# Ten of eleven projection tiles of a sparse-attention group computed in pairs by seven block products

**Profile.** How to read it: one execution, slowest core, us unless ns; L and a number is a source line. 1 busy time by engine, 2 the same in 40 slices (tenths; PEclk the granted TensorE clock), 3 DMA queues, 4 the chain that set the end, 5 groups by cost and what they waited for, 6 DMA issues and landing times. The chain is left out here.

```text
span 1702.1 us, 22928 instructions
## 1 busy us (share of the span) xinstructions
PE 1497.7 (88%) x8058; PEld 1168.8 (69%) x8058; DVE 713.2 (42%) x1824; ACT 525.3 (31%) x946; POOL 109.8 (6%) x150
## 2 busy tenths in 40 slices
PE   6989999999997889999999998998774888888497
PEld 3878788888876677787767766876552666666285
DVE  2047666765676101001550452263463454445312
ACT  4234245334423111012332332233342333433102
POOL 0011122112111000000001000000000000000000
PEclk7989999999999999999999998999796999999888
DMA  6065255535433270034015106202304655553111
GB/s 187 4 199 176 76 177 176 150 101 174 153 113 113 77 197 1 26 93 118 26 44 119 50 1 137 64 10 61 88 1 84 142 150 150 160 149 92 61 50 50
DMA packets 141353, 170.20 MB, mean 100 GB/s; under 512 B 46533, under 2 KB 108349, under 8 KB 140941
## 3 DMA queue, kind: packets, MB, share of 16 engines
q1 hardware_dynamic: 129688, 128.60, 27.2%
q0 software_dynamic: 11584, 40.57, 8.7%
HBM read 149.20 MB, written 24.32 MB: 102 GB/s over the span
## 5 line engine op out<-in xcount | busy, mean ns | idle before, releaser
L274 PE MATMUL psum<-arena 128*128 128x260 f32 x1536 | 357.8, 391 | 7.4 <-DMA arena<-in_ssd_w_in 7.4
L274 PEld LDWEIGHTS psum<-arena 128*128 128x128 f32 x1536 | 292.5, 193 | 61.4 <-DMA arena<-in_ssd_w_in 7.8
L1504 PE MATMUL psum<-arena 128*128 128x260 f32 x1408 | 330.5, 391 | 3.2 <-PEq L193 2.4
L1504 PEld LDWEIGHTS psum<-arena 128*128 128x128 f32 x1408 | 265.5, 192 | 59.1 <-issue 14.4
L327 PE MATMUL psum<-arena 128*128 128x128 f32 (+9 forms) x1372 | 204.3, 294 | 101.1 <-DVE arena L1796 24.0
L327 PEld LDWEIGHTS psum<-arena 128*128 128x128 f32 (+9 forms) x1372 | 160.0, 151 | 153.8 <-issue 70.3
L1062 PE MATMUL psum<-arena 128*128 128x260 f32 x656 | 152.5, 397 | 6.7 <-PEq L595 4.8
L1062 PEld LDWEIGHTS psum<-arena 128*128 128x128 f32 x656 | 130.0, 199 | 28.6 <-issue 7.1
L1199 PE MATMUL psum<-arena 128*128 128x252 f32 x512 | 116.5, 386 | 5.3 <-ACT arena L1194 5.3
L1720 ACT ACTIVATE arena<-arena 128x128 f32<-128x128 f32 (+3 forms) x128 | 71.9, 562 | 131.0 <-DVE arena L1813 126.0
L1199 PEld LDWEIGHTS psum<-arena 128*128 128x128 f32 x512 | 98.3, 195 | 19.9 <-issue 4.3
(11 more groups left out here) (263 smaller groups left out, 1587.9 us busy)
## 6 DMA issues: line engine op xcount, KB each, us to landing
arena<-in_cache_kv SPq DMA_DIRECT2D x125, 256.0 KB, 4.6
arena<-in_ssd_w_in SPq DMA_DIRECT2D x16, 1024.0 KB, 5.6
arena<-in_nsa_w_in SPq DMA_DIRECT2D x16, 1024.0 KB, 5.3
arena<-scr_rows POOLq DMA_DIRECT2D x16, 520.0 KB
arena<-in_ssd_w_in SPq DMA_DIRECT2D x16, 512.0 KB
arena<-scr_rows POOLq DMA_DIRECT2D x8, 1024.0 KB, 6.6
arena<-in_state_ssm POOLq DMA_DIRECT2D x16, 512.0 KB, 7.2
out_ssm_sample<-arena POOLq DMA_DIRECT2D x16, 512.0 KB, 7.1
```

The source lines that it names most:

```text
L274: mm = nc.tensor.matmul(psum[:, b + h, 0:HALF], w[:, k, n % 2 * P:(n % 2 + 1) * P], xn[:, k, h * HALF:(h + 1) * HALF], start=(k == 0), sto ...
L1504: mm = nc.tensor.matmul(psum[:, pair + h, 0:HALF], w[:, k, at * P:(at + 1) * P], xn[:, k, h * HALF:(h + 1) * HALF], start=(k == 0), stop=( ...
```

**Starting point.**

| what | value |
| --- | --- |
| time, three runs | median 1717.38 us (1709.99, 1717.38, 1724.42) |
| profiled execution, first to last instruction | 1702.1 us (the page gives no other time for it) |
| TensorE matmuls busy | 1497.7 us, 88% |
| VectorE busy | 713.2 us, 42% |
| ScalarE busy | 525.3 us, 31% |
| GpSimd busy | 109.8 us, 6% |
| mean granted TensorE clock | 0.933 of full speed |

**Task.**

```python
def nsa_layer(x, q_start, past_kv, past_win, norm_w, w_in, pe, w1, w2, w_out, rel_bias):
    g, dh, h = NSA_N_KV, NSA_HEAD_DIM, NSA_N_HEADS            # 4, 64, 16; D_MODEL 1024
    u = rmsnorm(x, norm_w) @ w_in
    cuts = np.cumsum([NSA_WIDTH, 4 * NSA_KV_WIDTH, 2 * NSA_KV_WIDTH, h * N_BRANCH]).tolist()
    q, kv, kvw, gate, z = jnp.split(u, cuts, axis=-1)
    ...
    o = nsa_mix(q, q_start, kv_full, kvw_all, kw_pos0, pe, w1, w2, rel_bias)   # three softmax branches
    mixed = jnp.einsum('btchd,bthc->bthd', o * jax.nn.silu(z), gate)
    y = x + mixed.reshape(bsz, t, NSA_WIDTH).astype(x.dtype) @ w_out
    return y, kv, kvw_all
```

**Change tried.** Tiles are taken in pairs (256 outputs). The weight block of a pair, the input and the output are each cut in two by two: 512 by 512 inputs, 128 by 128 outputs, 260 by 260 columns. Seven products of four matmuls (Strassen's scheme in Winograd's form) replace eight. GpSimd forms four sums of weight blocks for each pair; VectorE forms four sums of input blocks once, before the first group, in the room of the residual, which is stored to memory and loaded again before the output projection. Each product is half a PSUM bank; ScalarE copies two results of a pair out and VectorE adds five. The window tile is computed as before. The SiLU of the last z pair is now a second pass.

```diff
+    xn4 = xn.rearrange("p (z k) (h t) -> p z h k t", z=2, h=2)
+    xc = arena.block[:, xT_at:xT_at + 4 * 4 * HALF].rearrange("p (c k t) -> p c k t", c=4, k=4)
     def gates_dve(dve):
+        dve.wait_ge(st_x, 16 * KT)
+        nc.vector.tensor_tensor(xc[:, 0], xn4[:, 0, 1], xn4[:, 0, 0], ALU.subtract).then_inc(combined, 1)
+        nc.vector.tensor_tensor(xc[:, 2], xn4[:, 1, 1], xn4[:, 0, 1], ALU.subtract).then_inc(combined, 1)
+        dve.wait_ge(combined, 1)
+        nc.vector.tensor_tensor(xc[:, 1], xn4[:, 1, 1], xc[:, 0], ALU.subtract).then_inc(combined, 1)
+        dve.wait_ge(combined, 3)
+        nc.vector.tensor_tensor(xc[:, 3], xn4[:, 1, 0], xc[:, 1], ALU.subtract).then_inc(combined, 1)
+        dve.wait_ge(combined, 4)
...
+        for n in range(KT):
+            sp.wait_ge(added, n + 1)
+            sp.dma_start(scr_x[:, n, :], xT[:, n, :]).then_inc(st_x, 16)
...
+    sum_rows = mixed[:, 6:8].rearrange("p k t -> p (k t)")
+    w_sums = [room.rearrange("p (k n) -> p k n", k=4) for room in (sum_rows[:, 0:512], sum_rows[:, 512:1024], take(512))]
...
+    PAIRS = ((slot_a, ld_a, 32, 16, qraw), (slot_b, ld_b, 80, 64, kvraw[:, 0:2]), (slot_a, ld_a, 32, 32, zraw2[:, 2:4]),
+             (slot_b, ld_b, 80, 80, zraw2[:, 0:2]), (slot_d, ld_d, 16, 16, zs2[:, 4:6]))
...
+    PIECES = (((1, 4), (1, 5)), ((1, 6),), ((None, 0),), ((None, 1),), ((2, 0), (2, 1)), ((2, 2), (2, 3)), ((2, 4), (2, 5)),
+              ((2, 6), (3, 0)), ((3, 1), (3, 2)), ((3, 3), (3, 4)), ((3, 5),), ((3, 6),))
...
+            def weight_sums(g, p, first=False):
+                _slot, s, per, v, _dst = PAIRS[p]
+                pool.wait_ge(s, g * per + v)
+                if not first:
+                    pool.wait_ge(m_full.sem, m_full.at(g, 7 * p - 1))
+                nc.gpsimd.tensor_tensor(w_sums[0], w_block(p, 0, 1), w_block(p, 1, 1), ALU.add).then_inc(s_sum.sem, 1)
+                pool.wait_ge(s_sum.sem, s_sum.at(g, 4 * p + 1))
+                nc.gpsimd.tensor_tensor(w_sums[1], w_sums[0], w_block(p, 0, 0), ALU.subtract).then_inc(s_sum.sem, 1)
+                nc.gpsimd.tensor_tensor(w_block(p, 0, 1), w_block(p, 0, 0), w_block(p, 0, 1), ALU.subtract).then_inc(s_sum.sem, 1)
+                pool.wait_ge(s_sum.sem, s_sum.at(g, 4 * p + 2))
+                nc.gpsimd.tensor_tensor(w_sums[2], w_block(p, 1, 0), w_sums[1], ALU.subtract).then_inc(s_sum.sem, 1)
...
-            def project(g, n, first=False, part=None):
...
+            def product(g, p, m):
+                _slot, s, per, v, _dst = PAIRS[p]
+                bank = (p + m) % 2
+                if m == 0:
+                    pe.wait_ge(s, g * per + v)
+                    if p == 2:
+                        pe.wait_ge(w_out.sem, w_out.at(g, 1))
+                    elif p:
+                        pe.wait_ge(c_sum.sem, c_sum.at(g, 5 * p - 1))
+                    elif not (isinstance(g, int) and g == 0):
+                        pe.wait_ge(c_sum.sem, c_sum.at(g, 0))
+                elif m == 1:
+                    if p == 2:
+                        pe.wait_ge(w_out.sem, w_out.at(g, 2))
+                    elif p:
+                        pe.wait_ge(c_sum.sem, c_sum.at(g, 5 * p))
+                    pe.wait_ge(s_sum.sem, s_sum.at(g, 4 * p + 2))
+                elif m == 2:
+                    pe.wait_ge(c_copy.sem, c_copy.at(g, 2 * p + 1))
+                elif m == 3:
+                    pe.wait_ge(c_sum.sem, c_sum.at(g, 5 * p + 1))
+                elif m == 4:
+                    pe.wait_ge(c_copy.sem, c_copy.at(g, 2 * p + 2))
+                    pe.wait_ge(s_sum.sem, s_sum.at(g, 4 * p + 3))
+                elif m == 5:
+                    pe.wait_ge(c_sum.sem, c_sum.at(g, 5 * p + 2))
+                    pe.wait_ge(s_sum.sem, s_sum.at(g, 4 * p + 4))
+                else:
+                    pe.wait_ge(c_sum.sem, c_sum.at(g, 5 * p + 3))
+                w = (w_block(p, 0, 0), w_sums[1], w_block(p, 1, 0), w_sums[0], w_block(p, 0, 1), w_sums[2], w_block(p, 1, 1))[m]
+                x = (xn4[:, 0, 0], xc[:, 1], xn4[:, 1, 0], xc[:, 0], xc[:, 2], xn4[:, 1, 1], xc[:, 3])[m]
+                for k in range(4):
+                    mm = nc.tensor.matmul(half_bank(bank), w[:, k, :], x[:, k, :], start=(k == 0 and m in (0, 1, 3, 4)),
+                                          stop=(k == 3), skip_group_check=m in (2, 5, 6))
+                mm.then_inc(m_full.sem, 1)
+            def window_half(g, h):
+                if h == 0:
+                    pe.wait_ge(ld_c, g * 32 + 32)
+                pe.wait_ge(c_sum.sem, c_sum.at(g, 9 + h))
+                for k in range(KT):
+                    mm = nc.tensor.matmul(half_bank(h), slot_c[:, k, :], xn[:, k, h * HALF:(h + 1) * HALF],
+                                          start=(k == 0), stop=(k == KT - 1))
+                mm.then_inc(w_full.sem, 1)
...
+                def products(p, lo, hi):
+                    if p == 4:
+                        for m in range(lo, hi):
+                            product(i, 4, m)
                     elif more:
-                        project(i + 1, n - 2, part=part)
-                nxt(0)
-                pe.wait_ge(t_out.sem, 8 if first else t_out.at(i, 5))
+                        for m in range(lo, hi):
+                            product(i + 1, p, m)
+                products(4, 0, 4)
...
-                        at = pieces.index(k)
-                        nxt(5 + at // 2, at % 2)
+                        for p, m in PIECES[pieces.index(k)]:
+                            if p is None:
+                                window_half(i + 1, m)
+                            else:
+                                product(i + 1, p, m)
...
+            def copy(g, p, j):
+                act.wait_ge(m_full.sem, m_full.at(g, 7 * p + 2 * j + 1))
+                nc.scalar.activation(c_block(p, 0, 1 - j), half_bank(p % 2), ACT.Copy).then_inc(c_copy.sem, 1)
...
+            def block_sum(g, p, j):
+                dve.wait_ge(m_full.sem, m_full.at(g, 7 * p + (2, 4, 5, 6, 7)[j]))
+                if j == 0:
+                    dve.wait_ge(c_copy.sem, c_copy.at(g, 2 * p + 1))
+                else:
+                    dve.wait_ge(c_sum.sem, c_sum.at(g, 5 * p + j))
+                out = (c_block(p, 1, 0), c_block(p, 1, 1), c_block(p, 1, 1), c_block(p, 0, 1), c_block(p, 1, 0))[j]
+                term = (c_block(p, 0, 1), c_block(p, 1, 0), c_block(p, 1, 1), c_block(p, 1, 0), c_block(p, 1, 0))[j]
+                bank = (p + (1, 1, 0, 1, 0)[j]) % 2
+                nc.vector.tensor_tensor(out, half_bank(bank), term, ALU.add).then_inc(c_sum.sem, 1)
...
+                block_sums(4, 0, 5)
+                block_sums(0, 0, 2)
...
+                    if more and k in pieces:
+                        for p, m in PIECES[pieces.index(k)]:
+                            if p is not None and m not in (0, 2):
+                                block_sum(i + 1, p, (1, 3, 4, 5, 6).index(m))
...
+            sp.dma_start(xT, scr_x).then_inc(ld_res, 16)
...
```

More of the change, by code:

```diff
@@ L1050, in _ @@
                 if "sync" in extra:
-                    extra["sync"](sp)
+                    extra["sync"](sp, added)
             @block.tensor
@@ L1454, in _, with turn @@
         def _(pool):
-            def turn(i, first=False):
-                pool.wait_ge(t_out.sem, t_out.at(i, 5))
+            def weight_sums(g, p, first=False):
[9 more added lines that the diff above has]
+                nc.gpsimd.tensor_tensor(w_sums[2], w_block(p, 1, 0), w_sums[1], ALU.subtract).then_inc(s_sum.sem, 1)
+            def turn(i, more=True, first=False):
+                pool.wait_ge(c_sum.sem, c_sum.at(i, 10))
+                pool.wait_ge(w_out.sem, w_out.at(i, 2))
                 if not first:
@@ L1478, in turn @@
                 ins.then_inc(cap_done.sem, 1)
-            turn(0, True)
-            with pool.Fori(1, G) as i:
+                if more:
+                    for p in range(1, NP):
+                        weight_sums(i + 1, p)
+            for p in range(NP):
+                weight_sums(0, p, p == 0)
+            turn(0, first=True)
+            with pool.Fori(1, G - 1) as i:
                 turn(i)
+            turn(G - 1, more=False)
             pool.wait_ge(cap_done.sem, G)
@@ L1550, in turn @@
                 mm.then_inc(hid_full.sem, 1)
-                nxt(1, 0)
+                products(4, 4, 5)
                 pe.wait_ge(hraw_out.sem, hraw_out.at(i, 1))
@@ L1567, in turn @@
                 mm.then_inc(cb_full.sem, 1)
-                nxt(2)
+                products(0, 0, 4)
                 pe.wait_ge(q_ready.sem, q_ready.at(i, 1))
@@ L1577, in turn @@
                 mm.then_inc(sc_full.sem, 1)
-                nxt(3)
+                products(0, 4, 7)
                 pe.wait_ge(pcn_done.sem, pcn_done.at(i, 1))
@@ L1585, in turn @@
                 mm.then_inc(pct_full.sem, 1)
-                nxt(4)
+                products(1, 0, 4)
                 pe.wait_ge(pct_out.sem, pct_out.at(i, 2))
```

(31 more changed lines are left out.)

90 lines of the change are left out of this document (54 added, 36 removed).

**Predicted.** TensorE was taken to bound the attention stage: 37.6 us removed, less 5 (loop ends), 9 (waits), 2.5 (input sums) and 1 (start), gives 20 us and 1697 us, range 1680 to 1716.

**Outcome.** Change in run time: -1.0%.

The kernel after the change took 1698.81 us (median of six runs, 1696.32 to 1702.44), the one before 1716.24 us (six runs, 1709.99 to 1724.42): ratio 0.9899, 95% interval 0.9868 to 0.9930. That is 17.4 us less, and 1698.81 us against the 1697 us predicted. The profiled executions differ by 7.0 us only (spans 1702.1 and 1695.1 us): that of before was one of its fastest, and the parts outside the attention stage differ between executions, so the stages are compared.

The account below looks back on a forecast made before the run.

Parts of the forecast that it names:

- The main cause: TensorE's projections: seven products for eight in five pairs remove 80 matmuls over four groups, 37.6 us off the pace-setting engine.
- Waits for copies and sums: Products wait for copies and sums queued in order behind softmax work on ScalarE and VectorE: 3 us a turn, 9 us.
- the feared case: Each of 140 products waits 0.4 us for the sum or copy ahead: 56 us added, 1736 us; slower by over 1%: 0.16.
- The start: Before the first products, GpSimd's weight sums, about 0.91 us each, four to a pair: perhaps 1 us lost.
- Input sums: Four sums of 1040 elements at 1.24 us between normalised input and first product, half hidden behind the gates: 2.5 us.
- The floor at a loop's end: Last four steps of a turn lose 8 matmuls, reaching the softmax floor; with four output sums, 5 us off for three turns.
- the residual's round trip: The residual's store to memory and load back was said to lie off the path; no term was taken off for it.

Follow-up runs that it names:

- the transfers in order: Kernel after the change with early duplications: group 0's strips loaded before the opening, each turn's strips first, next group's weights after key duplications; 1679.83 us, ratio to before 0.9793.

**Why the time came out as predicted, and which terms were wrong.**

The time fell by 17.4 us (1716.24 to 1698.81 us, ratio 0.9899, 0.9868 to 0.9930), and 1697 us was predicted. The main cause is the one named: TensorE sets the pace where most of the products stand, and seven products for eight take 80 matmuls from it; its projection time fell from 330.5 to 294.7 us. The prediction expected 17.5 us of the 37.6 us so removed not to reach the end. In the traces the attention stage, from the last norm multiplications before the first projection to the last group's last branch sum, went from 619.0 to 601.6 us: 20.2 us did not reach the end. But this loss lay elsewhere than the terms said.

- **Waits for copies and sums, put at 9 us: 2 us at most.** In the opening, up to group 0's attention loop, the first 144 matmuls took 66.31 us where 160 took 72.77 us, without a gap, and TensorE waits 0.3 us in all for VectorE's sums ahead of its products. The first three parts of a loop keep 0.7 us of the 3.8 us removed there, and 0.5 us of this went away when GpSimd formed no weight sums. With every output sum formed twice, 43 us more on VectorE, the stage grew by 3.2 us. This also settles the feared case, 0.4 us at each of 140 products. The next product covers the sum: four matmuls take 1.9 us, a sum 0.43 us.
- **The start, put at 1 us for the weight sums: 10.9 us, by a mechanism that was overlooked.** This is the largest loss. GpSimd works in order, and it also issues group 0's key duplications, copies that TensorE needs next. Before, these went out at 730.9 us, in the shadow of the projections; after, they stood behind the sums of all five pairs, to 761.4 us. TensorE then waited 7.08 us, and what followed ran slower: the next 64 instructions took 6.55 us, not 3.71, and the granted clock from 770 to 780 us was 0.50, the lower level of 1.2 GHz, where it had been 1.00. Another 1.5 us is a wait for the compressed branch's softmax: VectorE's multiplication there took 1.46 us beside GpSimd's sums, 0.68 us without them. Issued after the third pair, the duplications no longer held TensorE up and the opening fell from 135.5 to 131.6 us, but then the bias strips held it up for 6.9 us, behind the next group's weights. With strips first and weights last the opening fell to 120.2 us (135.9 before the change), and the stage without the last group from 482.2 to 461.8 us. The kernel before gains from that order too (499.4 to 485.8 us).
- **Input sums, put at 2.5 us: nothing.** They end before the gates do; from the last norm multiplications to the first projection it is 14.61 us in both kernels.
- **The floor at a loop's end, put at 5 us: 5.7 us (1.9 us in each of three loops), from steps that were misread and with a second cause.** The prediction let eight matmuls leave the last four steps of a loop and take them from 19.26 us to a floor of 15.24 us. But 19.26 us was the four steps before the last four, which lost four of the eight and fell to 17.53 us. The last four took 17.4 us before, lost four matmuls and stayed at 17.4 to 17.6 us. The softmax chain is one cause: the last group takes 16.0 to 16.2 us there with no product at all. The other is that GpSimd's weight sums hold up VectorE. In these steps a sum of two rows in memory took 1.23 to 1.29 us beside them and 0.69 us alone, and two scalings of 256 columns 0.86 and 0.74 us. With the last pair's sums kept back until the last scaling (the transfers in order, the next group's first pair split otherwise) the row sum took 0.69 us and the last four steps 16.8 us, against 17.6 to 17.8 us with the transfers in order alone. Elsewhere two scalings of 128 columns took 2.21 us beside the sums and 0.60 us alone. With a second product in the last place two scalings of 384 columns took up to 2.52 us, and 0.87 us with the sums kept back; the last four steps, 18.5 to 19.0 us with that product, then took 16.2 to 17.1 us. The Trainium skill, SBUF — State Buffer, section "Who interferes with whom", says that GpSimd and VectorE share one pair of ports, that tensor_scalar can enter a two-port mode that takes it, and that the one that issues second is blocked for the other's whole instruction. By that rule the traces agree: the two scalings of 2.21 us end 0.1 us after GpSimd's next sum starts, and the output sums, which read one operand from PSUM, kept their 0.43 us.

So that the sum came out right is luck: two of its terms erred in opposite directions, some 9 us of waits and input sums that were not there, and 10 us of opening that were not seen. What the change is worth with the transfers out of the way is 24.0 us in the stage without the last group, of 35.6 us for the matmuls removed there. With the transfers in order, the compressed softmax covered by a fourth product and a fuller last place whose sums come a step later, the kernel took 1671.53 us, 0.9727 of the time before (0.9695 to 0.9760). Not settled: what the residual's round trip costs, which the prediction put at nothing, since the parts outside the stage differ by several us between executions; and why the last group's turn varies from 119 to 126 us.

**What to carry to other kernels.**

When work moves to an idle engine, list what that engine issues afterwards: here TensorE never waited for its sums themselves, and the transfers queued behind them cost 7 us and a slower stretch of TensorE. Look at each stage's next wait before counting a removal, since a transfer that used to land in the shadow of the removed work becomes the limit. Keep long GpSimd instructions away from VectorE's memory to memory steps where these are on the chain that ends a stage; a short wait on the right signal took 0.8 to 2.8 us off the last four steps of a turn, though no run shows that as a gain in the whole time.

**What the runs showed of the hardware that was not expected.**

- A VectorE scaling of 128 columns, 0.34 us alone, took up to 1.31 us beside GpSimd's sums (0.60 to 2.21 us for two). A sum of two rows in memory went from 0.69 to 1.29 us, while the 35 output sums that stood beside GpSimd's work, with one operand in PSUM, kept their 0.43 us. The effect goes both ways: one of GpSimd's sums of 512 elements took 1.54 us beside VectorE's work, against 1.09 us.
- A weight sum of 512 elements cost GpSimd 1.09 to 1.28 us where VectorE was not in its way, where a quarter of the 2048 elements' 3.64 us is 0.91 us. Whether part of the cost is fixed is not shown: the larger instruction is a multiplication by a repeated operand, not the same sum.
